# The DeltaNet state chain of a hybrid decoder layer: W and U replaced by one product of T with beta V minus the old state's share, in half steps of two heads

### Which function is being tuned?

```
A = I + strict_lower((beta k) k^T * decay)
u, w = solve(A, [beta v, beta k exp(g)])
qk = q k^T * decay;  q_dec = q exp(g);  k_dec = k exp(g_last - g)

def step(state, (u, w, qk, q_dec, k_dec, g_last)):
    v_new = u - w @ state
    o     = q_dec @ state + qk @ v_new
    state = state * exp(g_last) + k_dec^T @ v_new
```

### What does the change do?

W and U are no longer made. With T applied to a difference, v_new = T (beta v - beta k exp(g) state), the chain becomes `ks` (keys times the old state), `residual` (on VectorE, in place on VB, which holds beta v), `tr` (T times the residual, which is v_new), `v_new` (a copy out of PSUM, on ScalarE), `kv` and `state`. Each of these works in two half steps of two heads, with a semaphore count for each half and a bank for each: KS and KV in B0 and B1, T times the residual in B2 and B3. `residual` and `state` issue one instruction for each head. `state` takes the decay into the same instruction, and the tile Sg is gone. The projection's jobs are split into pieces of 2, 3 and 3 matmuls, between `ks` and `tr`, between `tr` and `kv`, and behind `kv`; the loop starts with J_E at c = 0, one chunk earlier. Keys are multiplied straight from kT, so the front stage makes no beta k exp(g) any more, and ScalarE's KD waits for the transpose alone. The wait for s_PT moves behind the first products of `level` to the products that write B0 and B1. The two reciprocals of 260 columns become four of 130 (`q_inverse`). TF moves to where UW lay.

```diff
-    def wt_room():
-        return bank(B, 0)
 ...
+    def ks_room(half):
+        return bank(B, half)[:, 0:2 * P]
+    def tr_room(half):
+        return bank(B, 2 + half)[:, 0:2 * P]
+    def kv_room(half):
+        return bank(B, half)[:, 0:2 * P]
+    def half_no(c, half):
+        return 2 * c + half + 1
 ... SyncE
-        sp.wait_ge(s_s, HC)
+        sp.wait_ge(s_s, 2 * HC)
-        sp.wait_ge(s_vn, 3)
+        sp.wait_ge(s_vn, half_no(3, 1))
-        sp.wait_ge(s_vn, NC - 1)
+        sp.wait_ge(s_vn, half_no(NC - 1, 1))
 ... ScalarE
         def kv_front(c):
-            act.wait_ge(s_wr, c + 1)
+            act.wait_ge(s_kt, c + 1)
 ...
-        def u_evac(c):
-            act.wait_ge(s_up, c + 1)
-            nc.scalar.activation(UW[c // HC][:, c % HC, :, 0, :], heads(u_room()), ACT.Copy).then_inc(s_u, 1)
+        def v_new(c):
+            for half in range(2):
+                act.wait_ge(s_tr, half_no(c, half))
+                nc.scalar.activation(vn[:, c % 2, 2 * half:2 * half + 2], heads(tr_room(half)), ACT.Copy).then_inc(s_vn, 1)
 ... VectorE
         def kv_front(c):
-            dve.wait_ge(s_kt, c + 1)
-            nc.vector.tensor_tensor(UW[hf][:, cl, :, 1, :], heads(kv_front_room(c, 0)),
-                                    bc(wrs[:, c, :].unsqueeze(2), [P, NH, P]), ALU.mult).then_inc(s_wr, 1)
             dve.wait_ge(s_vt, c + 1)
-            nc.vector.tensor_tensor(UW[hf][:, cl, :, 0, :], heads(kv_front_room(c, 1)),
+            nc.vector.tensor_tensor(VB[hf][:, cl], heads(kv_front_room(c, 1)),
                                     bc(betar[:, c, :].unsqueeze(2), [P, NH, P]), ALU.mult).then_inc(s_vb, 1)
 ...
+        def residual(c):
+            for half in range(2):
+                dve.wait_ge(s_ks, half_no(c - 1, half))
+                for h in range(2 * half, 2 * half + 2):
+                    v = VB[c // HC][:, c % HC, h, :]
+                    ins = nc.vector.scalar_tensor_tensor(v, heads(ks_room(half))[:, h % 2, :], wrs[:, c, h:h + 1], v,
+                                                         ALU.mult, ALU.add)
+                ins.then_inc(s_r, 1)
+        def q_inverse(i):
+            dve.wait_ge(s_qms, 2)
+            part = slice(i * OWN, (i + 1) * OWN)
+            nc.vector.reciprocal(qms[:, part], qms[:, part]).then_inc(s_qms, 1)
         def state(c):
+            for half in range(2):
+                dve.wait_ge(s_cp, half_no(c, half))
+                if c:
+                    dve.wait_ge(s_s, half_no(c - 1, half))
+                for h in range(2 * half, 2 * half + 2):
+                    to, filled = St[:, (c + 1) % 3, h, :], heads(kv_room(half))[:, h % 2, :]
+                    if c:
+                        ins = nc.vector.scalar_tensor_tensor(to, St[:, c % 3, h, :], egl[:, c, h:h + 1], filled,
+                                                             ALU.mult, ALU.add)
+                    else:
+                        ins = nc.vector.tensor_copy(to, filled)
+                ins.then_inc(s_s, 1)
 ...
         for c in range(1, NC - 1):
+            residual(c)
             own(J_E + c - 1)
-            v_new(c)
-            wt_evac(c + 1)
+            if c < NH:
+                q_inverse(c)
             state(c)
 ... TensorE
-        pe.wait_ge(s_PT, 4)
         for l in range(LEVELS):
             level(l)
 ...
-        uw(0)
-        uw(1)
-        kv(0)
         pe.wait_ge(s_xc, PAIRS)
-        for c in range(1, NC - 1):
-            own_job(J_E + c - 1)
-            ws(c)
-            uw(c + 1)
+        for c in range(NC - 1):
+            if c:
+                ks(c)
+            own_job(J_E + c, 0, 2)
+            tr(c)
+            own_job(J_E + c, 2, 5)
             kv(c)
+            own_job(J_E + c, 5, KT)
+        ks(NC - 1)
+        own_job(J_E + 7, 0, 2)
+        tr(NC - 1)
         pe.wait_ge(s_qd, 2)
         outputs(0)
-        own_job(J_E + 6)
-        ws(NC - 1)
-        own_job(J_E + 7)
+        own_job(J_E + 7, 2, KT)
         outputs(1)
         own_job(J_E + 8)
```

More of the change, by code:

```diff
@@ L1346, in state @@
-        def state(c):
[L1348 to L1358, removed]
+        def residual(c):
[6 more added lines that the diff above has]
+                ins.then_inc(s_r, 1)
@@ L1662, in _, with own_job @@
             ins.then_inc(s_job, 2)
[L1664 to L1670, removed]
-            if j == J_4:
-                pe.wait_ge(s_scev, UNITS)
+        def own_job(j, k0=0, k1=KT):
+            if k0 == 0:
+                wait_weights(pe, j)
+                if j == J_OW:
+                    pe.wait_ge(s_xo, 1)
+                    pe.wait_ge(s_ev, J_OW)
+                else:
+                    pe.wait_ge(s_ev, own_ring(j))
+                if j == J_4:
+                    pe.wait_ge(s_scev, UNITS)
+                if j == J_E + 1:
+                    pe.wait_ge(s_tf, PAIRS)
             t = slice(0 if j < J_AQ else XO - OWN, XO)
             out = own_room(j)[:, 0:t.stop - t.start]
-            for k in range(KT):
+            for k in range(k0, k1):
                 ins = own_product(j, out, k, xow[:, k, t], k == 0, k == KT - 1)
-            ins.then_inc(s_job, 1)
+            if k1 == KT:
+                ins.then_inc(s_job, 1)
         def n_front(c):
@@ L1901, in level @@
                         pe.wait_ge(s_t, e - 1)
+                    else:
+                        pe.wait_ge(s_PT, 4)
                     for hf, cl, k, h in chunks_of(q_):
@@ L1946, in _, with ks, tr @@
         corner()
-        def uw(c):
+        def ks(c):
+            cl = slice(c * P, (c + 1) * P)
+            for half in range(2):
+                pe.wait_ge(s_s, half_no(c - 1, half))
+                for h in range(2 * half, 2 * half + 2):
+                    ins = mm(heads(ks_room(half))[:, h % 2, :], kT[:, h, cl], St[:, c % 3, h, :], start=True, stop=True)
+                ins.then_inc(s_ks, 1)
+        def tr(c):
             hf, cl = c // HC, c % HC
+            if c == 0:
+                pe.wait_ge(s_tfz, 2)
+                pe.wait_ge(s_qms, 2)
@@ L1950, in uw @@
             pe.wait_ge(s_tf, c // 2 + 1)
             pe.wait_ge(s_td, c // 2 + 1)
-            if c == 0:
-                pe.wait_ge(s_tfz, 2)
-                pe.wait_ge(s_t, e_no(LEVELS - 1, PAIRS - 1) + 1)
-            else:
-                pe.wait_ge(s_wt, c)
-            for h in range(NH):
-                ins = mm(heads(wt_room())[:, h, :], UW[hf][:, cl, h, 1, :], TF[hf][:, cl, h, :], start=True, stop=True)
-            ins.then_inc(s_wtp, 1)
-            if c:
-                pe.wait_ge(s_u, c)
@@ L1979, in kv @@
         def kv(c):
             hf, cl = c // HC, c % HC
-            if c:
-                pe.wait_ge(s_vn, c)
-            else:
-                pe.wait_ge(s_u, 1)
-                pe.wait_ge(s_qms, 2)
-            for h in range(NH):
-                v = vn[:, c % 2, h, :] if c else UW[0][:, 0, h, 0, :]
-                ins = mm(heads(kv_room())[:, h, :], KD[hf][:, cl, h, :], v, start=True, stop=True)
-            ins.then_inc(s_cp, 1)
+            if c == 0:
+                pe.wait_ge(s_t, e_no(LEVELS - 1, PAIRS - 1) + 1)
@@ L1992, in outputs @@
+            for half in range(2):
+                pe.wait_ge(s_vn, half_no(c, half))
+                for h in range(2 * half, 2 * half + 2):
+                    ins = mm(heads(kv_room(half))[:, h % 2, :], KD[hf][:, cl, h, :], vn[:, c % 2, h, :], start=True,
+                             stop=True)
+                ins.then_inc(s_cp, 1)
         def outputs(i):
```

83 lines of the change are left out of this document (25 added, 58 removed).

### What did one profiled run look like?

One profiled execution on the slowest core, in us unless ns is written; L12 is line 12 of the kernel. 1 busy time (PEld: TensorE's weight loads), 2 busy tenths in 40 slices (PEclk: granted clock), 3 DMA queues, 4 the chain that ended last, 5 costly groups with the idle time before them and its releaser, 6 DMA issues.

```text
span 522.4 us, 12427 instructions; the slowest of 8 cores (516.6 to 522.4 us)
## 1 busy us (share of the span) xinstructions
PE 500.6 (96%) x4773; PEld 455.4 (87%) x4773; DVE 281.5 (54%) x551; ACT 187.2 (36%) x329; POOL 68.1 (13%) x52
## 2 busy tenths in 40 slices
PE   8699999999999999999999888999999999999994
PEld 8577687878999999887789888999999999999783
DVE  2692184654823102777676655375451555555985
ACT  2781345455230101212217305222202433335772
POOL 1120411113284041220000100000000000000000
PEclk9899999999999999999899989999999999999998
DMA  7990530211242056865257612129578999999971
GB/s 210 310 313 28 166 85 33 82 40 41 80 122 82 2 162 163 226 169 113 49 111 164 169 40 85 41 82 290 202 248 272 287 289 304 298 284 303 296 278 40
DMA packets 42473, 85.67 MB, mean 164 GB/s; under 512 B 15920, under 2 KB 23472, under 8 KB 42416
## 3 DMA queue, kind: packets, MB, share of 16 engines
q1 hardware_dynamic: 42416, 84.88, 54.5%
HBM read 79.63 MB, written 5.24 MB: 162 GB/s over the span
## 4 chain that ended last, share of the span: by engine, by line
PE 80%; DMA 6%; DVE 5%; issue 4%; ACT 3%; SPq 2%; DVEq 0%; POOLq 0%; ACTq 0%
PE A L1492 23%; PE A L1497 6%; PE A L1498 6%; PE A L1499 6%; PE B L2110 5%; PE A L2054 2%; DMA w_raw<-wt 2%; PE A L1659 2%; PE A L1660 2%; PE A L1661 2%; PE A L1892 2%; SPq L583 2%; PE A L1879 2%; PE B L1958 1%; DMA w_ext<-wt 1%
## 5 line engine op out<-in xcount | busy, mean ns | idle before, releaser
L1497 PE MATMUL A<-xh,w_hi 128*128 128x512 f32 (+2 forms) x176 | 66.4, 377 | 1.5 <-DVE xl L1000 1.0
L1498 PE MATMUL A<-xl,w_hi 128*128 128x512 f32 (+2 forms) x176 | 64.9, 369 | 0.0
L1499 PE MATMUL A<-xh,w_lo 128*128 128x512 f32 (+2 forms) x176 | 64.8, 368 | 0.0
L1492 PE MATMUL A<-xow,w_raw 128*128 128x130 f32 (+1 forms) x480 | 59.9, 279 | 0.3 <-DMA w_raw<-wt 0.3
L385 POOL TENSOR_TENSOR w_lo<-w_raw,w_hi 128x1024 fp32r<-128x1024 f32 x18 | 44.2, 2470 | 112.2 <-ACT w_hi L719 112.2
L1492 PEld LDWEIGHTS A<-xow,w_raw 128*128 128x128 f32 x480 | 57.2, 194 | 0.5 <-issue 0.5
L1062 DVE SCALAR_TENSOR_TENSOR cs<-pr,prm,cs 128x1024 f32<-128x1024 f32 x24 | 36.8, 1534 | 25.1 <-ACT cs L784 23.5
L719 ACT ACTIVATE w_hi<-w_raw 128x1024 fp32r<-128x1024 f32 x28 | 29.1, 1053 | 38.6 <-PE A L1661 23.2
L1497 PEld LDWEIGHTS A<-xh,w_hi 128*128 128x128 f32 x176 | 33.3, 189 | 9.4 <-issue 4.6
L1492 PE MATMUL A<-hn,w_ext 128*128 128x130 f32 x352 | 40.0, 274 | 0.0
L1492 PEld LDWEIGHTS A<-hn,w_ext 128*128 128x128 f32 x352 | 39.7, 190 | 0.0
(11 more groups left out here) (314 smaller groups left out, 967.3 us busy)
## 6 DMA issues: line engine op xcount, KB each, us to landing
w_raw<-wt SPq DMA_DIRECT2D x94, 512.0 KB, 5.4
w_ext<-wt SPq DMA_DIRECT2D x36, 512.0 KB, 6.3
xraw<-xT SPq DMA_DIRECT2D x8, 512.0 KB, 15.1
t_d<-solT SPq DMA_DIRECT2D x4, 512.0 KB, 8.0
V<-v_d SPq DMA_DIRECT2D x6, 256.0 KB, 5.3
v_d<-V SPq DMA_DIRECT2D x1, 1024.0 KB, 7.4
T<-t_d SPq DMA_DIRECT2D x2, 512.0 KB, 6.0
TT<-t_d SPq DMA_DIRECT2D x2, 512.0 KB, 6.9
```

The lines of the kernel that those rows point to most:

```text
L1492: return mm(out, raws[raw_slot(j)][:, k * P:(k + 1) * P], x, start=first, stop=last)
L1497: mm(out, wh, high, start=first, stop=False)
L1498: mm(out, wh, low_, start=False, stop=False)
L1499: return mm(out, wl, high, start=False, stop=last)
```

### How fast was the old version?

| what | value |
|---|---|
| median of three runs (range) | 522.59 us (521.38 to 522.62) |
| profiled execution: its own time | 523.9 us |
| profiled execution: span of the slowest core | 522.4 us |
| spans of the 8 cores | 516.6 to 522.4 us |
| TensorE busy | 500.6 us (96%) |
| VectorE busy | 281.5 us (54%) |
| ScalarE busy | 187.2 us (36%) |
| GpSimd busy | 68.1 us (13%) |

### What was expected?

TensorE's multiplying was taken to bound the kernel, the state chain and the feed-forward both being dense. The chain's 5.4 and the front's 0.5 made 5.9 us off 522.59, so 516.7 us, range 513.7 to 520.4.

### What happened to the run time?

Faster: a run takes 1.5% less time than it did.

The changed kernel takes 515.24 us, the median of four runs (513.86 to 515.91), against 522.61 (521.38 to 524.42) for the kernel before on the same chip: a ratio of 0.9853, 95% interval 0.9817 to 0.9889. The prediction was 516.7 within 513.7 to 520.4. The profiled execution took 515.66 us with a span of 513.9; the page shows core 7.

What follows compares the result with a forecast made beforehand.

Steps and rivals of the forecast that it cites:

- The groups and the chain: State chain: eight W groups go, new waits add 2.4 us; stage 41.7 instead of 47.1, 5.4 us less.
- The wait in W's place: Rival, state chain: costlier hand-overs make the chain's latency the pace; 520.2 us, chance 0.13.
- No wait at all: Rival, chain and front: shorter returns and starts, and the front's full gain; 513.8 us, chance 0.11.
- The DMA: Rival, feed-forward: DMA engines at their limit, so TensorE comes earlier and waits at the end; 522.3 us, chance 0.06.
- The clock: Rival, chain: short TensorE stops lower the granted clock, 1.7 us a fall; 528.6 us with seven falls, chance 0.04.
- The front and the inverse: Ahead of the chain: shorter waits for KD and s_PT give 0.5 us, between 0 and 1.0.
- the landing of the third pair's blocks: In `level`: blocks land at 295.8, needed at 296.7, so at most 0.9 us can be gained on this core.

Runs made afterwards that it cites:

- whole hand-overs: Changed kernel with each step of the chain waiting for both halves of the step ahead; 532.13 us, ratio to before 1.0199.
- 3, 2 and 3: Changed kernel with a job's pieces of 3, 2 and 3 matmuls instead of 2, 3 and 3; 514.05 us, ratio to before 0.9864.

### Why was the prediction right, and where it was wrong?

**The groups and the chain: right.** Eight groups at 0.894 and waits of 2.4 gave a stage of 41.7; it is 41.7. Putting eight such groups back gave 47.3 (323.57 to 370.92) where the old chain had 47.1. In the chunk 4.83 was forecast and 4.79 came, with the waits where they were placed: for the residual (0.17 and 0.08 in the steady chunk forecast, 0.06 and 0.15 measured), none for the copy, and for the state (0.03 and 0.08 forecast, 0 and 0.12 measured). The first half was over-priced by the start (0.31 after the last product's issue where 0.34 was taken) and the return to TensorE: the half should end 0.605 after 335.26, at 335.87, and T starts at 336.01, so 0.15 where 0.20 was taken.

**The rivals.** The wait in W's place is what the whole hand-overs show, 7.11 a chunk; the half steps are why it did not come. No wait at all was near, and 3, 2 and 3 come nearer. The DMA took nothing back: the earlier trace rows and the feed-forward's row above show the same rate, with TensorE busy throughout. The clock stayed at 1.00 in the chain.

**The front and the inverse: wrong by a factor of three to four.** The step that failed is the term of 0.5 us, with a bound of 0 to 1.0. It measured 2.0 at `level`'s start on every core and 1.4 to 2.2 in the mean span. Two readings made it small. First, KD was to begin 0.7 earlier and its wait of 0.78 to shrink to 0.3. Counted from issue the wait's price was 0.94 (280.85 + 1.79 to 283.58 in the trace of before), and all of it went. ScalarE on core 7:

```profile
274.61 2.19 ACT L837 ACTIVATE KD<-B,ekd 128x128 f32<-128x128 f32 x8 [5.30 <-PE B L1832]
...
279.71 4.25 ACT L837 ACTIVATE KD<-B,ekd 128x128 f32<-128x128 f32 x16
```

The first KD starts 0.70 behind the first transpose of k (273.91), where it was 1.50 (275.57 to 277.07), and the first two take 2.19 instead of 2.34, as the second does not wait for VectorE either: together 0.95. Second, both gains were capped by the landing of the third pair's blocks on the core that the page showed. On core 7 this cap held, more sharply than forecast, as the DMA issues of the changed kernel at 289.0 to 289.6 us show against the earlier trace rows (KB each, us to landing):

```profile
TT<-t_d SPq DMA_DIRECT2D x1, 512.0 KB, 7.6
```

On five of eight cores it had landed in time. There another thing was late, which the prediction did not name: X, VectorE's reading of the first pairs, stands in VectorE's queue behind kq, q and qms, which TensorE no longer waits for. VectorE on core 0:

```profile
292.82 0.76 DVE L1300 TENSOR_SCALAR qms<-B 128x260 f32<-128x260 f32 x2
293.49 1.28 DVE L1307 TENSOR_TENSOR X<-A,cst 128x512 f32<-128x512 f32 x2
```

So on these cores 0.7 to 0.8 of the 1.0 that s_PT's wait had cost came back two pairs later. That the mean span gained 1.6 all the same goes with the stops marked "issue", which are 1.4 us with the wait gone and 3.0 with it.

**Why the miss cost so little.** The term is small beside the chain's 5.4: the gain ahead of the chain was some 2 us instead of 0.5, the time 515.2 instead of 516.7. That the time still lies inside the forecast's own range of 514.9 to 518.9 is in part luck: its lower end allows for waits of 0.15 us a chunk, which did not come (0.32), and so had room for what the front gave beyond its bound of 1.0.

**The stops marked "issue".** With this code they stand at the same instructions on core after core (behind the 29th record of a group of L1907, behind the 112th of L1893, and with s_PT's wait put back behind the 126th of L1880), and only their length changes, 0.3 to 2.4 us. Between the 126th record of L1880 and the 29th of L1907 lie 127 matmul records, each with a weight load, so some 254 instructions. The page counts the packets of a DMA queue that it labels "instruction" (packets, MB, share of the engines):

```profile
q8 instruction: 39, 0.64, 0.6%
```

That is 39 packets of 16 KB for the 9418 records of matmuls and weight loads that the page counts, about 241 for each packet. The stops fit these packets in time. On core 7 of the changed kernel one runs from 313.44 to 315.50, and TensorE goes on at 316.82 after a stop of 1.14. In the traces of all thirteen runs there are 162 such stops of 0.3 us or more between `level` and the chain, and every one ends 0.95 to 1.62 us behind the end of such a packet, whatever its own length; of moments taken at random in that stretch about one in seven lies so. It looks as if TensorE waits there for its own instructions. That is a coincidence in time over many stops and not an experiment, since no run here changed the supply.

### What carries over to other kernels?

When a serial chain is interleaved with independent work, work out two numbers for a step, what the engine must issue and what the chain's own latency is, and run the chain bare to check the second: if they are equal, as here (4.47 and 4.47), only half steps and the lengths of the pieces between them decide what is left. A cap read on one core must be read on all cores before it goes into the sum, and a stop that vanishes is to be looked for in the next queue, here VectorE's. Where stops without a releaser stand in a stretch, taking a named wait out of it need not shorten it; the packets that bring instructions are worth laying beside such stops.

### What did the runs show of the hardware that was not expected?

After the stop of 4.04 us on core 7 the same 64 matmul records took 3.60 us instead of 2.08, and the window of that stage reads a clock of 0.95; after 0.73 us on core 0 they took 2.08. The length of the stop alone does not decide it: after 3.01 us on core 2 they took 3.43, after 2.89 on core 1 2.08, and in the whole hand-overs' kernel after 1.23 us on core 6 2.42. In the chain with whole hand-overs stops of up to about 1 us, three in every 7.1 us, left the clock at 1.00. In the changed kernel's profiled execution the mean granted clock of the eight cores was 0.989 to 0.995, with TensorE busy for 96% of the span on the slowest. Stops of TensorE that no engine ends fell together with packets of instructions, as told above.
